# A diffusion step on one core: the adaLN products moved to four column groups of the array

## What was changed

Product k of a piece now goes to the column group k mod 4 of the array: its two rows of output land at partitions 0, 32, 64 or 96, and each group sums two of the eight products. ScalarE copies four pairs of rows a bank in place of one. The rows buffer has 128 partitions and is cleared once on VectorE; the turn multiplies all 128 partitions with `pick`, a 128 x 2 matrix with ones where a partition is 0 or 1 within its group, so the four partial sums are added there. `pick` is made on VectorE from the identity. In the recurrence, eight of the sixteen `early` pieces now stand ahead of the sums of the norm, which came first before.

```diff
+COLS = 32
 class Modulation:
+    def clear(self, dve):
+        for g in range(2):
+            self.nc.vector.memset(self.rows[:, g, :], 0.0)
+        dve.drain().then_inc(self.cleared, 1)
     def pe(self, pe):
         for k in range(KD):
-            last = self.nc.tensor.matmul(self.row_ps[g % 2][0:2, P * j:P * j + P], self.cst.cond[:, k, :],
-                                         self.slots[n % depth][:, k, :], start=(k == 0), stop=(k == KD - 1))
+            q = COLS * (k % (P // COLS))
+            last = self.nc.tensor.matmul(self.row_ps[g % 2][q:q + 2, P * j:P * j + P], self.cst.cond[:, k, :],
+                                         self.slots[n % depth][:, k, :], start=(k < P // COLS), stop=(k >= KD - P // COLS))
     def turn(self, pe, g):
-            last = self.nc.tensor.matmul(self.col_ps[:, self.GROUP * g + j, :], self.rows[0:2, g % 2, P * j:P * j + P],
-                                         self.cst.ident[0:2, 0:2], start=True, stop=True)
+            last = self.nc.tensor.matmul(self.col_ps[:, self.GROUP * g + j, :], self.rows[:, g % 2, P * j:P * j + P],
+                                         self.cst.pick[:], start=True, stop=True)
     def act(self, act, g):
-        self.nc.scalar.activation(self.rows[0:2, g % 2, :], self.row_ps[g % 2][0:2, :], ACT.Copy).then_inc(self.copied, 1)
+        if g == 0:
+            act.wait_ge(self.cleared, 1)
+        for q in range(0, P, COLS):
+            last = self.nc.scalar.activation(self.rows[q:q + 2, g % 2, :], self.row_ps[g % 2][q:q + 2, :], ACT.Copy)
+        last.then_inc(self.copied, 1)
 # rec_mixer, TensorE
-            pe.wait_ge(const_in, 64)
+            pe.wait_ge(picked, 1)
             pe.wait_ge(ones_set, 1)
-            norm.pe(pe)
             pe.wait_ge(sil, 1)
             for n in range(split):
+                if n == split // 2:
+                    norm.pe(pe)
                 early.pe(pe)
             early.pe_end(pe)
 # rec_mixer, VectorE
             nc.vector.memset(cst.ones[:], 1.0)
+            early.clear(dve)
+            later.clear(dve)
             dve.drain().then_inc(ones_set, 1)
             dve.wait_ge(const_in, 64)
+            nc.vector.tensor_reduce(cst.pick[:], cst.ident[:].rearrange("p (j c) -> p c j", c=COLS)[:, 0:2, :], AX, ALU.add)
+            dve.drain().then_inc(picked, 1)
 # peer_select, VectorE
+            if mod:
+                mod.clear(dve)
```

More of the change, by code:

```diff
@@ L62, in __init__ @@
         self.loaded = self.made = 0
+        self.cleared = sem("ada_cleared")
+    def clear(self, dve):
+        for g in range(2):
+            self.nc.vector.memset(self.rows[:, g, :], 0.0)
+        dve.drain().then_inc(self.cleared, 1)
     def sp(self, sp):
@@ L222, in rec_mixer @@
         adab = sb("rec_adab", [P, NMOD * KD, 2])
-        rows = [sb(f"rec_rows{i}", [2, 2, BANK]) for i in range(2)]
+        rows = [sb(f"rec_rows{i}", [P, 2, BANK]) for i in range(2)]
         wst = sb("rec_wst", [P, 5, KD, P])
@@ L252, in rec_mixer @@
         ones_set = sem("rec_ones_set")
+        picked = sem("rec_picked")
         small_in = sem("rec_small_in")
@@ L969, in peer_select @@
             mod = Modulation(nc, cst, ada[0], adab, ada[2], [sb(f"sl_wst{i}", [P, KD, P])[:] for i in range(4)],
-                             [q[:] for q in mod_ps], sb("sl_rows", [2, 2, BANK]), mod_cols[:], 0, NMOD * KD, "_sl" + tag)
+                             [q[:] for q in mod_ps], sb("sl_rows", [P, 2, BANK]), mod_cols[:], 0, NMOD * KD, "_sl" + tag)
         span, ex_at, row_at, pair_at = select_times(pairs)
@@ L1871, in program @@
         cst.ident = sb("ident", [P, P])
+        cst.pick = sb("pick", [P, 2])
         cst.normw = None
```

## The program it belongs to

```python
cond_ctx = jax.nn.silu(c_ctx)[None, :]
cond_lat = jax.nn.silu(c)
for i in range(DEPTH):          # DEPTH = 2, D_MODEL = 1024, 128 context and 512 latent tokens
    mod_p = (cond_ctx @ ada_w[i] + ada_b[i]).reshape(1, N_MOD, 1, D_MODEL)     # N_MOD = 6
    mod_s = (cond_lat @ ada_w[i] + ada_b[i]).reshape(Bs, N_MOD, 1, D_MODEL)
    hp = _modulate(_rms_norm(xp, norm_w[i, 0]), mod_p[:, 0], mod_p[:, 1])
    hs = _modulate(_rms_norm(xs, norm_w[i, 0]), mod_s[:, 0], mod_s[:, 1])
    ...                          # mixer (recurrence or attention), residual gated by mod[:, 2]
    hp = _modulate(_rms_norm(xp, norm_w[i, 1]), mod_p[:, 3], mod_p[:, 4])
    ...                          # PEER, residual gated by mod[:, 5]
```

## The kernel as it stood

| | before |
|---|---|
| median of three runs | 4609.01 us (4603.92 to 4616.82) |
| the profiled execution, its own time and its span | 4616.82 us, 4616.9 us |
| TensorE (PE) busy | 4106.9 us, 89% |
| VectorE (DVE) busy | 3093.6 us, 67% |
| ScalarE (ACT) busy | 1007.2 us, 22% |
| DMA | 1104.90 MB, 239 GB/s over the span |

### One profiled run, no edit

The page is one execution under the profiler, slowest core; times in us unless marked ns, Lnnn a source line. Parts: engine busy times, 40 slices in busy tenths (PEclk is TensorE's granted clock), DMA queues, the critical chain, the costliest instruction groups (busy, mean ns, idle before and its releaser), DMA issues. The chain is left out here.

```text
span 4616.9 us, 55146 instructions
## 1 busy us (share of the span) xinstructions
PE 4106.9 (89%) x19374; PEld 2383.0 (52%) x19374; DVE 3093.6 (67%) x6472; ACT 1007.2 (22%) x1581; POOL 703.9 (15%) x548
## 2 busy tenths in 40 slices
PE   7999999989997779999998877998887779989998
PEld 5776775555554445544444555564454444434443
DVE  1656552577889977766663666368897978756664
ACT  2111110222335431100001154213334441000000
POOL 0000000002221112222220000001221113322220
PEclk9999999999998889999999999999998889999999
DMA  4111132229997889999992100116887889999994
GB/s 152 39 38 40 37 108 79 75 87 381 374 358 296 314 326 385 371 402 399 389 375 69 37 1 20 66 51 244 316 304 292 311 301 397 411 381 385 385 402 177
DMA packets 294118, 1104.90 MB, mean 239 GB/s; under 512 B 30960, under 2 KB 133488, under 8 KB 224880
## 3 DMA queue, kind: packets, MB, share of 16 engines
q0 software_dynamic: 74752, 539.00, 29.3%
q1 hardware_dynamic: 142512, 312.81, 19.2%
q10 hardware_dynamic: 76608, 249.86, 14.1%
HBM read 1007.18 MB, written 94.37 MB: 239 GB/s over the span
## 5 line engine op out<-in xcount | busy, mean ns | idle before, releaser
L779 POOL DMA_INDIRECT room_p<-in_uv,ga_eidx_p x512 | 686.2, 1340 | 3115.2 <-DVEq L806 1961.5
L1339 PE MATMUL ex_psF_p<-ex_vst_p,ex_gh_p 128*128 128x512 f32 x1848 | 816.1, 597 | 25.6 <-DVE ex_gh_p L1415 19.8
L805 DVE SCALAR_TENSOR_TENSOR ga_acc_p<-room_p,ga_ge_p,ga_acc_p 128x1024 f32<-128x1024 f32 x504 | 625.1, 1282 | 21.9 <-issue 1.7
L791 DVE CUSTOM_DVE_ANT_0 room_p<-room_p,hx_p 128x1024 f32<-128x1024 f32 x512 | 605.9, 1219 | 15.5 <-DMA room_p<-in_uv,ga_eidx_p 11.5
L1339 PEld LDWEIGHTS ex_psF_p<-ex_vst_p,ex_gh_p 128*128 128x128 f32 x1848 | 351.8, 192 | 456.3 <-issue 444.8
L1339 PE MATMUL ex_psF_p<-eh_ust_p,ex_gh_p 128*128 128x512 f32 x1224 | 535.2, 596 | 11.9 <-DVE ex_gh_p L1415 11.9
L899 PE MATMUL sl_psH_p<-h_hi_p,eh_uhi_p 128*128 128x384 bf16 x1056 | 352.8, 334 | 86.0 <-DVE eh_ulo_p L865 60.9
L865 DVE TENSOR_TENSOR eh_ulo_p<-eh_ust_p,eh_uhi_p 128x1024 bf16<-128x1024 f32 x256 | 311.1, 1224 | 126.5 <-ACT eh_uhi_p L858 108.8
L1339 PEld LDWEIGHTS ex_psF_p<-eh_ust_p,ex_gh_p 128*128 128x128 f32 x1224 | 233.6, 191 | 308.2 <-issue 308.1
L899 PE MATMUL sl_psH_p<-h_lo_p,eh_uhi_p 128*128 128x384 bf16 x1056 | 352.2, 334 | 0.0
L899 PE MATMUL sl_psH_p<-h_hi_p,eh_ulo_p 128*128 128x384 bf16 x1056 | 351.6, 333 | 0.0
(11 more groups left out here) (252 smaller groups left out, 5815.1 us busy)
## 6 DMA issues: line engine op xcount, KB each, us to landing
eh_ust_p<-in_uT SPq DMA_DIRECT2D x256, 512.0 KB, 8.2
ex_vst_p<-in_uv ACTq DMA_DIRECT2D x154, 512.0 KB, 8.3
eh_ust_p<-in_uv ACTq DMA_DIRECT2D x102, 512.0 KB, 8.5
gates<-gt_gs_p ACTq DMA_DIRECT2D x24, 2048.0 KB, 7.9
ex_gst_p<-gates SPq DMA_DIRECT2D x128, 384.0 KB, 16.2
hidden<-eh_ge_p ACTq DMA_DIRECT2D x204, 192.0 KB, 5.6
ex_est_p<-hidden SPq DMA_DIRECT2D x204, 192.0 KB, 16.2
rec_wst<-in_ada_w SPq DMA_DIRECT2D x48, 512.0 KB, 3.5
```

The lines of the kernel that those rows point to most:

```text
L779: self.nc.gpsimd.indirect_dma_start(self.slot[s % self.RING], None, self.uv, bass.IndirectOffsetOnAxis(self.eidx[:, s:s + 1], 0)).then_inc ...
L791: nc.vector.tensor_tensor_reduce(out=row, in0=row, in1=self.hx[:, s // W, :], scale=1.0, scalar=0.0, op0=ALU.mult, op1=ALU.add, accum_out= ...
L805: nc.vector.scalar_tensor_tensor(acc[:], row, self.gw[:, s:s + 1], acc[:], op0=ALU.mult, op1=ALU.add)
L1339: last = nc.tensor.matmul(psF[:, t, x, :], gh[n % 3][:, P * t:P * t + P], vbuf[vslot[n]][:, BANK * x:BANK * x + BANK], start=(n == 0), sto ...
```

## Measured

New time over old: 0.9911, so faster.

The kernel takes 4567.11 us (median of four runs, 4556.64 to 4577.44) against 4608.88 us before (four runs, 4603.92 to 4616.82): a ratio of 0.9911 with a 95% interval of 0.9887 to 0.9935, 42 us less. The forecast was 4547 us, so the time is 20 us above it and inside the range. The profiled execution took 4558.38 us, with a span of 4556.9.

A forecast was written before the change was run, and what follows sets the result against it. The prediction took TensorE as the busiest engine in all three changed stretches, with loads, VectorE's chain and DMA as the next limits. Gains of 15, 32 and 15 us sum to 62 us, giving 4547 us, range 4515 to 4588.

The forecast's parts named there:

- The direction and the mechanism: Changed products, 181 us of TensorE: overlap in different column groups cuts a piece to perhaps 0.35 to 0.4 of its time.
- The last head: Last head of the recurrence: about 38 us off TensorE, then VectorE's chain of 54.89 us becomes the limit; 32 us gained.
- The start: Start to first projection: about 18 us off TensorE, weight loads run under the norm, then limit the second half; 15 us.
- far from busy: ScalarE's added copies: three more of 0.59 us a group, 24 groups, counted as a small cost.
- without a gap worth naming: Start: TensorE waits for constants until 18.39 us, then runs practically without gaps to the first projection at 65.82 us.
- The selection stage: Selection stage: about 57 us off TensorE, but DMA has 4 to 6 per cent left of 360 us; only 15 us gained.
- The rival: Changed products: moving data or weight loads serialise the four groups, TensorE work stays 181 us; 4612 us, no separate chance given.

## Looking back

### Why the prediction was right, and which term was not

**The direction and the mechanism were right.** The main cause of the 42 us is that the eight products of a piece (128 columns of the modulation matrix) no longer run one behind the other: spread over four column groups they overlap, and in the last head of the recurrence, where TensorE was the limit, that took 31.6 us off the stretch. With the groups alone, in the old order, this stretch took 81.0 us (112.4 before, 80.8 with the change) and the kernel 4565.34; with the new order alone it took 112.6 us. The piece behind a first one cost 1.74 us before (3.65 us for two pieces less 1.91 for one) and 0.44 us after (1.06 less 0.62), about four to one, and the changed products hold TensorE for 60.5 us in place of 181. I had taken 0.35 to 0.4 of the time; measured is 0.33. The Trainium skill, TensorE: Matmul & The Clock Gate, section Measured speedup vs the span model, gives 2.38 for three column tiles with 512 moving columns; this trace, with four tiles and 128 moving columns, shows 3.1 for a lone piece (1.91 to 0.62 us) and about 4 for one behind another.

**The last head was right.** Forecast were 32 us, measured 31.6 from the last projection's last product to the out-projection (112.4 to 80.8 us). TensorE was busy for 97.59 of 112 us there and VectorE's reads of the recurrence's tiles waited 28.8 us for it; after, they wait 0.9 us and TensorE is busy for 58.24 of 81 us. That VectorE's chain, 54 us of work with its hand-overs, now sets the pace, as the prediction said, is read from these waits; no run shortened it. The near hit is partly luck: the prediction gives no working for 32 of the 38 us that it expected to come free, and the products there gave up 42 us (60.95 to 18.99).

**The start was a little short.** Forecast were 15 us, with the loads as the limit; measured are 11.0. Moving the norm's sums alone, with products as slow as before, left the first projection at 65.6 us and the time at 1.0008 of the kernel before; with fast products, putting the sums back ahead cost 2.7 us in one execution. So the order lets loads run under the sums as the prediction said, but for little. The products themselves held TensorE for 16.8 us less there (28.59 to 11.83). What I left out is the copies, which I called far from busy: four of them take 2.38 us a bank in place of 0.59, and the turn behind them (the product that makes columns of the rows) waits for all four. TensorE's turns waited 4.4 us for copies at the start (0.99, 0.93 and 2.50), against 0.7 before, and 1.9 us of waits for loads were added. The largest wait lies at the last step, where nothing was left to run beside it; the prediction's "without a gap worth naming" passed over this end, where TensorE stood idle for 3.24 us before the first projection already.

**The selection stage was mis-sized.** In this stage, in which the first PEER picks its experts, I took 15 us, from the share that DMA had left (0.94 to 0.96 busy). Measured are 2.7 us, and about 1 us of these is its products': with them and their copies put back into one group, the stage took 363.3 against 362.1 us and the kernel 4561.25 us, so the 62 us by which its products got shorter bought next to nothing. About 10 of them went to the expert products beside them, which ran longer at a lower clock (248.5 to 258.6 us), and most of the rest became waits: TensorE's for the low parts of the expert tiles, which VectorE makes, grew from 15.9 to 63.6 us. The step that failed is to read the free share of one resource as the gain, as though DMA were the only limit behind TensorE. Two limits stood there at nearly the same height: DMA, at 0.94 of its share, and the program of VectorE, which was busy for 306 of 362 us and waited 25.4 us for ScalarE between. Taking 20.6 MB of loads out shortened the stage by 6.4 us, taking 31 us of work from VectorE by 3.6, and both together by 20.1, twice the sum. How the two hold each other, and what holds the stage at 342 us then, is open.

**The sum.** 15 + 32 + 15 us were forecast; the three stretches show 11.0 + 31.6 + 2.7 = 45.3, and the medians of the whole kernel 42. The stretches between them lost 1.6 us more, those behind changed by no more than their spread. So 62 us became 42 mainly by the selection stage (12 us short) and the start (4 short); the rest is within the spread of the runs. The rival, that the groups would not overlap, is refuted by the piece's time, and its 4612 us by the 4567.11 measured.

### What to carry to other kernels

A product with two stationary columns left room in the array for three more beside it: a piece spread over four column groups took a third to a quarter of its time. Where K is cut into pieces, the pieces can go to different column groups and be summed by the product that turns the result. The gain is only what the next limit allows: take a stretch at a time, ask whether the freed engine's successor was waiting for it, and look for a second and third limit at the same height before the freed time is counted. Where a longer copy ends the stretch, it is paid on the path, however idle its engine is on average.

### What the runs showed of the hardware that was not expected

The weight loads overlap too. Two pieces' 32 loads ran over 3.36 us before and 0.76 us after, with the same 80 to 85 ns for one, though all groups use the same 128 rows. The prediction's rival had them as a possible bottleneck.

A faster TensorE was granted a lower clock. In the selection stage TensorE was busy for 347 of 365 us at a granted clock of 0.98 before, for 296 of 362 at 0.94 with the change, and for 344 of 364 at 0.99 with that stage put back; in the last head it went from 97.59 of 112 us at 0.94 to 58.24 of 81 at 0.88. With the four column groups but the norm's sums ahead of all pieces, as before the change, TensorE waited 3.97 us for a load at the start, and the clock stood at 0.61 over the 13 us from 36 us on, a mean of its two levels, 2.4 and 1.2 GHz. Four pieces took 3.59 us there at 0.51; three took 1.49 us at full clock in the changed kernel. The selection's expert products, which didn't change, went from a mean of 332 to 341 ns in that stage for the first of their three groups, and to 331 with the stage put back.
